# A decoder layer on eight cores: the first gate product ahead of the up products, and what moves with it

## What was changed

The gate product of tile 0 moves from behind up chunk 1 to ahead of up chunk 0. The output products take turns on banks 4-5 and 6-7. The ring has 11 places, so 9 instead of 7 chunks of the down weights are kept for the second pass. The gate weights are asked for at every third instead of every fourth place of the down stage, and the turns of tiles 0 and 1 come at places 21 and 25. The affine steps, casts and turns of tiles 2 and 3 each come one chunk later.

```diff
-NR = 9
+NR = 11
-    ring = [sb("ring%d" % i, [128, D], BF16, 191 * KB + 2 * KB * i) for i in range(NR)]
+    ring = [sb("ring%d" % i, [128, D], BF16, ((191 if i < 9 else -6) + 2 * i) * KB) for i in range(NR)]
-    GATE = (1, 4, 7, 10)
+    GATE = (0, 4, 7, 10)
     PLE = (3, 6, 9, 12)
     WO = (13, 14, 16, 17)
+    WO_BANK = (4, 6, 4, 6)
...
+            if w:
+                pe.wait_ge(s_x2, 4 * (w - 1) + 1)
+                gate(w - 1, 0, 4)
             for f in range(NF):
                 up(w, f, 0)
                 up(w, f, 1)
...
-                    if f in GATE:
+                    if f in GATE[1:]:
                         tt = GATE.index(f)
-                        if tt == 0:
-                            pe.wait_ge(s_x2, 4 * (w - 1) + 1)
-                        else:
-                            pe.wait_ge(s_gb, 4 * (w - 1) + tt)
+                        pe.wait_ge(s_gb, 4 * (w - 1) + tt)
                         gate(w - 1, tt, 4)
...
-                        if tt:
-                            pe.wait_ge(s_x1a, 4 * (w + 1) + tt)
+                        if tt >= 2:
+                            pe.wait_ge(s_x1a, 4 * (w + 1) + tt - 1)
                         elif w:
-                            pe.wait_ge(s_gb, 4 * w)
-                        wo(w + 1, tt, 4)
+                            pe.wait_ge(s_gm if tt else s_gb, 4 * w)
+                        wo(w + 1, tt, WO_BANK[tt])
...
-                if w and f in (2, 3):
-                    cast_x(1, w - 1, f)
+                if w and f in (3, 4):
+                    cast_x(1, w - 1, f - 1)
...
-                    add1(w + 1, WO.index(f - 1), 4)
+                    add1(w + 1, WO.index(f - 1), WO_BANK[WO.index(f - 1)])
...
-                    if f == 1:
+                    if f == 2:
                         affine(1, w - 1, 2)
-                    if f == 2:
+                    if f == 3:
                         affine(1, w - 1, 3)
...
-                if w and f in (3, 4):
-                    turn(1, w - 1, f - 1)
+                if w and f in (4, 5):
+                    turn(1, w - 1, f - 2)
...
-                if f % 4 == 2 and f < 32 and w < NW - 1:
-                    if f == 2:
+                if f % 3 == 1 and f < 24 and w < NW - 1:
+                    if f == 1:
                         sp.wait_ge(s_wo, 4 * (w + 2))
-                    load_wg(f // 4)
-                if f in (24, 28) and w < NW - 1:
-                    turn(1, w, (f - 24) // 4)
+                    load_wg(f // 3)
+                if f in (21, 25) and w < NW - 1:
+                    turn(1, w, (f - 21) // 4)
```

## The computation

```python
mix = jnp.concatenate([attn, gm], axis=-1) @ w_o[i]
x = _layernorm(ALPHA * x + mix, ln1_g[i], ln1_b[i])
a = _causal_dwconv(x @ w_ff_a[i], conv_w[i], conv_b[i])
ff = (jax.nn.gelu(a, approximate=False) * (x @ w_ff_b[i])) @ w_ff_down[i]
x = _layernorm(ALPHA * x + ff, ln2_g[i], ln2_b[i])
gate = jax.nn.sigmoid(x @ w_ple_gate[i] + b_ple_gate[i])
ple = gate * (p[i] @ w_ple_in[i])
x = _layernorm(ALPHA * x + ple, ln3_g[i], ln3_b[i])
```

## Where the time went without the edit

| what | value |
|---|---|
| time, median of 3 runs | 1900.24 us (1891.13 to 2014.8) |
| profiled execution: its time, its span | 1883.81 us, 1882.2 us |
| spans of the 8 cores | 1856.3 to 1882.2 us |
| granted clock over the span | 0.961 to 0.967 of full speed |
| TensorE busy | 1689.3 us, 90% of the span |
| VectorE, ScalarE, GpSimd busy | 60%, 45%, 12% |
| TensorE busy from 1300 to 1400 us | 96.55 us, clock 1.00 |
| a tile's sum after the down products (L1237) | 1.22 us on VectorE |
| turn of a cast tile, issue to landing, lowest / median / highest | 3.2 / 3.9 / 9.1 us |
| gate or output weight, issue to landing, median | 5.8 us |
| DMA share from 1300 to 1400 us | 0.80, 234 GB/s |

### Profiler output for the unedited kernel

The page is one execution under the profiler, slowest core; times in us unless marked ns, Lnnn a source line. Parts: engine busy times, 40 slices in busy tenths (PEclk is TensorE's granted clock), DMA queues, the critical chain, the costliest instruction groups (busy, mean ns, idle before and its releaser), DMA issues.

```text
span 1882.2 us, 35831 instructions; the slowest of 8 cores (1856.3 to 1882.2 us)
## 1 busy us (share of the span) xinstructions
PE 1689.3 (90%) x11208; PEld 788.8 (42%) x11208; DVE 1137.3 (60%) x1502; ACT 847.4 (45%) x1537; POOL 229.9 (12%) x477
## 2 busy tenths in 40 slices
PE   3988978878777899999999999999999999999993
PEld 1433434434454444444444444444444434444441
DVE  3864444646554557388378468558648728837735
ACT  3522214434776555255265345345435515526422
POOL 2332210000110101001001001010110100100001
PEclk9999998979887999999999999999999999999997
DMA  9688775666866465866957867776777695795551
GB/s 271 114 124 134 130 163 118 133 134 126 170 121 173 151 186 120 286 168 196 272 166 217 237 198 219 202 220 222 189 247 219 162 280 171 191 270 159 162 174 45
DMA packets 258084, 340.74 MB, mean 181 GB/s; under 512 B 111856, under 2 KB 139760, under 8 KB 256432
## 3 DMA queue, kind: packets, MB, share of 16 engines
q1 hardware_dynamic: 245712, 303.35, 56.0%
q0 software_dynamic: 11360, 33.00, 12.4%
q10 hardware_dynamic: 832, 2.10, 0.4%
HBM read 325.63 MB, written 51.77 MB: 201 GB/s over the span
## 4 chain that ended last, share of the span: by engine, by line
PE 59%; DVE 11%; issue 10%; DMA 9%; ACT 7%; SPq 3%; POOL 0%; DVEq 0%; ACTq 0%; POOLq 0%
PE ps L729 20%; PE ps L740 12%; PE ps L469 6%; PE ps L703 4%; PE ps L465 4%; DMA ring<-tape 3%; PE ps L655 3%; PE ps L558 2%; DVE cacc L1291 2%; DMA vscr<-vst 2%; PE ps L578 2%; PE ps L619 2%; ACT abuf L979 2%; DVE cacc L1294 2%; DVE gT L1311 2%
## 5 line engine op out<-in xcount | busy, mean ns | idle before, releaser
L729 PE MATMUL ps<-CC,ring 128*128 128x512 bf16 x2816 | 628.0, 380 | 20.0 <-DVE gT L1311 9.2
L729 PEld LDWEIGHTS ps<-CC,ring 128*128 128x128 bf16 x2816 | 273.8, 98 | 360.4 <-issue 36.7
L740 PE MATMUL ps<-ring,gT 128*128 128x512 bf16 x1408 | 311.6, 379 | 10.3 <-DMA ring<-tape 9.0
L989 ACT ACTIVATE cacc<-cacc 128x512 f32<-128x512 f32 x176 | 110.9, 630 | 313.0 <-DVE cacc L1294 313.0
L740 PEld LDWEIGHTS ps<-ring,gT 128*128 128x128 bf16 x1408 | 134.8, 98 | 184.6 <-issue 30.6
L1291 DVE SCALAR_TENSOR_TENSOR cacc<-abuf,cwb,cacc 128x512 f32<-128x512 f32 x176 | 131.9, 749 | 110.7 <-ACT cacc L982 110.5
L895 ACT ACTIVATE junk<-x,mvr 128x1024 bf16<-128x1024 f32 x96 | 109.5, 1141 | 196.3 <-POOL mvr L1422 196.3
L1311 DVE TENSOR_TENSOR gT<-cacc,ps 128x512 bf16<-128x512 f32 x176 | 120.5, 684 | 72.6 <-ACT cacc L989 65.0
L920 ACT ACTIVATE PT<-ps 128x1024 bf16<-128x1024 f32 (+1 forms) x124 | 122.4, 1012 | 76.8 <-PE ps L558 76.1
L979 ACT COPY abuf<-ps 128x512 f32<-128x512 f32 x176 | 101.8, 578 | 114.8 <-PE ps L729 114.8
L1237 DVE SCALAR_TENSOR_TENSOR x<-x,ps 128x1024 f32<-128x1024 f32 x32 | 37.8, 1219 | 184.9 <-PE ps L740 184.9
(11 more groups left out here) (140 smaller groups left out, 1888.0 us busy)
## 6 DMA issues: line engine op xcount, KB each, us to landing
ring<-tape SPq DMA_DIRECT2D x648, 256.0 KB, 3.9
wog<-tape SPq DMA_DIRECT2D x112, 256.0 KB, 5.8
tape<-wch POOLq DMA_DIRECT2D x84, 256.0 KB, 5.5
x<-x SPq DMA_DIRECT2D x32, 512.0 KB, 4.7
out<-x SPq DMA_DIRECT2D x32, 512.0 KB, 3.1
qkscr<-qst SPq DMA_DIRECT2D x64, 128.0 KB, 5.0
stage<-xT SPq DMA_DIRECT2D x14, 512.0 KB, 13.0
vscr<-vst SPq DMA_DIRECT2D x32, 128.0 KB, 4.4
```

What stands on the lines that cost most here:

```text
L729: ins = pe.matmul(ps[:, 2 * half + f % 2, :], lhsT=ring[m % NR][:, 128 * kc:128 * (kc + 1)], rhs=CC[:, kc, 512 * w:512 * (w + 1)], start=( ...
L740: ins = pe.matmul(ps[:, down_bank(tt) + hf, :], lhsT=gT[:, f, 128 * tt:128 * (tt + 1)], rhs=ring[m % NR][:, 512 * hf:512 * (hf + 1)], star ...
```

## Forecast, written ahead of the run

TensorE was taken to bound the blocks, so only its waits could be won: 8.4 + 3 + 4.5 - 2, or 14 us, under a before of 1900.2 or 1883.8 us. Likeliest 1881 us, range 1865 to 1900 us.

## Measured

Change in run time: +0.41%.

Over 20 runs of each kernel the median is 1895.49 us after the change and 1888.64 us before it. The ratio is 1.0041 with a 95% interval of 1.0022 to 1.006: a small loss, but a measured one. The profiled execution took 1896.26 us, its span is 1894.6 us, and its cores lie between 1853.1 and 1894.6 us. The ratio leaves out disturbed runs of both kernels, whose clocks had dropped on a die. Since 0.4 per cent is about the scatter of single runs, the two profiled spans cannot be set against each other alone; the wait for gated tiles, which repeats to 0.7 us on all eight cores, can.

A forecast was written before the change was run, and what follows sets the result against it.

The forecast's parts named there:

- TensorE bounds the blocks and only its waits can be won: Blocks' stretch, 700 to 1800 us: TensorE busy 95 to 99 per cent at clock 1.00; touchable waits 20.8 us in all.
- the wait for the sums at a block's start, 8.4 us, would go: First up product of seven blocks: a gate product of 3.62 us covers the residual sums, so about all 8.4 us go.
- two bank pairs for the output products would give 3 of 3.4 us: Output products: the next one starts while the last sum is read, saving about 3 of 3.4 us.
- half of the 9.0 us for ring chunks would go: Down products: eleven places drop two of 37 reloads per block and let loads run further ahead, saving 4 to 5 us.
- The crowding of gate weights that was feared: Down stage: gate weights crowd where DMA engines are nearly always busy, so only half the ring-chunk wait was counted as saved.
- the turned tile and the gate weights would be in time: Early gate product: both land in time; if some 6 us after the last down product, about 1940 us.
- The 3.9 us that the prediction gave the turn: Landing time assumed for the turned tile that the early gate product reads, with which it is in time.
- the wait for gated tiles, 9.2 us, may grow by 1 to 3 us, although the two affine steps were moved on by one chunk: Up products: the first ups lose the gate product that gave VectorE time; counted as 2 us against the gain.

## Afterwards

### Why the prediction was wrong

The forecast was 1881 us, made as about 14 us less than before; the kernel became 0.41 per cent slower (0.22 to 0.6), medians 1895.5 against 1888.6 us. The stated range, 1865 to 1900 us, holds the time, but the direction is wrong, and the range holds by its baseline: its upper end was the median before of three runs, 1900.2 us, which lay 11.6 us above that of 20 runs.

**The main cause.** TensorE's wait for VectorE's gated tiles (`gT`, the multiplication that frees the banks of an up chunk) grew from 9.2 to 36.5 us (means of eight cores), while the other waits that the change acts on fell from 18.0 to 1.4 us. Two parts of the change make this wait, in nearly equal shares and with 6.4 us more together than apart: with the gate product alone moved ahead (and the ring, banks and weights as changed) it is 20.6 us, with the affine steps and casts alone one chunk later 18.7 us, with neither 9.2 us, with both 36.5 us. The same four kernels took 0.9963, 0.9995, 0.9931 and 1.0041 of the time before. Some 4 us come on top (an estimate from blocks with and without a drop, 1.20 to 1.43 us each), because behind the longer of the two new waits in a block (2.51 us) the granted clock fell in 26 of 56 cases; with ScalarE's cast put ahead of its squares that wait was 1.56 us and the clock fell in none, so the drops hang on this wait and are no cause of their own.

**That TensorE bounds the blocks and only its waits can be won: right.** The stretch from the first down product of block 0 to that of block 7 changed by -0.68 per cent of the whole with both parts put back, -0.06 with the gate product alone put back and -0.35 with the steps alone put back, and the whole by -0.69, -0.05 and -0.37; for the changed kernel the two are 0.67 and 0.41, so there they agree in direction only. But at a clock of 1.00 only as long as its waits stay short: that a wait can also cost clock was not in the sum.

**That the wait for the sums at a block's start, 8.4 us, would go: right.** It is absent from the changed kernel's trace, and 8.3 us of it are back when the gate product stands behind chunk 1 again.

**That two bank pairs for the output products would give 3 of 3.4 us: right**, they gave all.

**That half of the 9.0 us for ring chunks would go: too small.** 0.8 us were left on the slowest core, and on the mean 6.1 us fell to 1.4. The crowding of gate weights that was feared did not show in a wait of a gate product. With the gate product and the steps both put back, the ring, bank pairs and weights alone are worth 0.7 per cent (0.4 to 1.0).

**That the turned tile and the gate weights would be in time: right, with the landing time put too short.** In the block around 1390 us the turn of tile 0 was issued at 1387.19 us and landed at 1394.42, the last gate weight was asked for at 1389.40 and landed at 1395.73, and the gate product started at 1397.77 us with no wait. The 3.9 us that the prediction gave the turn do not hold for this tile: on the slowest core of the kernel before its turns in the seven down stages took 6.3 to 9.0 us, the one at 1380.70 us 6.34, while all 56 turns there have a lowest of 2.8 and a median of 3.7. Over the eight cores of the changed kernel the turn landed at least 3.1 us and the last weight at least 1.7 us before the product.

**The step that failed: "the wait for gated tiles, 9.2 us, may grow by 1 to 3 us, although the two affine steps were moved on by one chunk".** It grew by 27 us, and with 2 us for it in the sum a gain of 14 us was forecast. The mechanism was named, its size was not worked out, and its "although" was the wrong way round: the late steps were taken for a relief and are about half of the load (9.5 us of the wait by themselves, against 11.4 of the gate product's move). What lay in the trace of before was enough to see it. Without gate product a chunk gives VectorE 3.45 us of TensorE's time. The convolution and multiplication need 0.75 + 0.75 + 0.68 us, an affine pair 2 x 1.28 us: 4.7 us in all, before the idle times in which VectorE waits for ScalarE. The gate product behind chunk 1 paid for one such chunk. One chunk later the steps also meet those of the third norm: in chunk 4 ScalarE has squares that start only after 0.95 us of waiting, and the cast of 1.03 us behind them delays its copy of chunk 5. When the cast alone went ahead of the squares, the wait of the up product of chunk 7 fell from 2.51 to 1.56 us.

The Trainium skill's page "Perfetto Trace Analysis", section "Optimizing Scalar/DVE Operations", says that ScalarE and VectorE can cause bubbles on other engines though they are not saturated. The trace agrees: VectorE is busy 60 per cent of the span and ScalarE 45, and VectorE stood idle 2.33 us just ahead of the convolution on which the 2.51 us hang.

**What the gate product's move is worth by itself.** Beside the kernel with ring, banks and weights alone it saves 8.3 us at the blocks' starts and costs 11.4 us of waits for gated tiles later; the stretch of the seven blocks became 6.2 us longer by it (the late steps alone: 11.5 us). The two kernels' intervals, 0.9924 to 1.0002 with it and 0.9902 to 0.996 without it, overlap, so that loss rests on the traces and not on the times.

### What to carry to other kernels

A product woven in between others is also the time in which the engines behind TensorE catch up: before it is moved, add up for each chunk what VectorE and ScalarE do in order, with the waits between them, against TensorE's time for that chunk. Moving steps "later" only relieves the chunk they leave; look up what the next one already holds, on every engine they pass. When a change has several parts, put single ones back and read one wait in all variants: here one line of the trace separated them at some tenths of a microsecond, where the times needed many runs to tell 0.4 per cent. A wait is to be priced with the clock that may fall behind it.

### What was not expected of the hardware

Behind a wait of 2.51 us between busy stretches of TensorE the granted clock fell in 26 of 56 cases: a product of 16 matmuls took 4.88 instead of 3.62 us, and a block 1.2 to 1.4 us more. With 1.56 us in the same place it fell in none of 56. Behind the wait of 3.0 us that each of the six kernels has once on each core it fell in 34 of 48. It fell behind shorter waits only where two came close together: where another wait, in all but three cases for a ring chunk, had ended 2.2 us before the end of the 1.20 us wait at a block's start, the clock fell in 5 of 49 cases, and in none of the 119 without one. The Trainium skill says on its page "Perfetto Trace Analysis", section "Matmul Optimizations", that the matmul engine scales its power by utilization, so that matmuls should run back to back; the trace agrees with that in direction, and shows that behind the 2.51 us wait the cost came in fewer than half of the cases.

Gate weights crowded closer into the down stage cost no waits: the DMA engines' share from 1300 to 1400 us was 0.81 on core 7 after the change and 0.80 before, and over the seven blocks the down products' waits fell from 9.0 to 0.8 us, with loads allowed to run two chunks further ahead.
